# Where the row factor of the norm is applied in the input projection, and which engine computes the rests of its weights

### Which function is being tuned?

```python
D_MODEL, SEQ, DEPTH, DEC_BATCH, DEC_SEQ = 1024, 512, 2, 8, 8

def rmsnorm(x, w):
    xf = x.astype(jnp.float32)
    y = xf * lax.rsqrt(jnp.mean(xf * xf, axis=-1, keepdims=True) + RMS_EPS)
    return (y * w.astype(jnp.float32)).astype(x.dtype)

def layer(l, x, offset, st):
    ...
    xn = rmsnorm(x, norm_mix_w[l])
    cols = xn @ w_in[l]
    ml_c, rw_c, ns_c = split_cols(cols, (ML_COLS, RW_COLS, NSA_COLS))
    qk_pre, ml_v, ml_o, ml_i, ml_f = split_cols(ml_c, ...)
    qk, conv_new = causal_conv(qk_pre, conv0, ml_conv_w[l], ml_conv_b[l])
    ...
```

### Which lines change?

- The row factor 1/rms of the norm is no longer in the operand. The operand is x times the norm's weight, split into high and low; the factor is multiplied in where a finished piece is taken out of PSUM. That is done by VectorE, no longer by ScalarE.
- VectorE subtracts to get the rests of the weights of all pieces but the first two of a layer, in place of GpSimd.
- VectorE's other work in the stretch is cut into smaller parts and put between the pieces; some steps move to a later piece.
- In layer 0 the first weights, then x in four parts, come first of all loads. For layer 1, the operand, the squares and the first piece's weights are made during the last part of layer 0's feed-forward.
- Some small tensors get other places in memory; one vector of constants is wider by 8 columns, and a constant table of 256 columns is left out.

```diff
-        def norm_act(a, tag, rs, final=False):
...
-        def norm_dve(v, tag, rs, w, final=False):
...
+        def first_act(a):
+            ac = nc.scalar
+            proj_hi(a, 0, 0)
+            ac.wait_ge(S("g_vec"), 16)
             for k in range(KD):
...
+                if k % 2 == 0:
+                    ac.wait_ge(S(f"g_x{k // 2}"), 16)
+                a(ac.mul(XH[:, k, :], x[:, k, :], V("nmix", k)), S("first_hi"))
+                if k >= 4:
+                    first_square_act(a, k - 4)
+            proj_hi(a, 1, 0)
+            for k in range(4, KD):
+                first_square_act(a, k)
...
+        def next_act(a, c):
+            ac = nc.scalar
+            ac.wait_ge(S("ex_out_free"), FREE_OUT + KD + c + 1)
+            a(ac.mul(XH[:, c, :], x[:, c, :], V("nnext", c)), S("next_hi"))
+            if c >= 3:
+                ac.wait_ge(S("next_added"), c - 2)
+            a(ac.activation(sq3[:, c if c == 0 else 1 + (c - 1) % 2, :], x[:, c, :], ACT.Square), S("next_squares"))
+
+        def next_dve(v, c):
+            ve = nc.vector
+            ve.wait_ge(S("next_hi"), c + 1)
+            v(ve.scalar_tensor_tensor(XL[:, c, :], x[:, c, :], V("nnext", c), XH[:, c, :].bitcast(F32), ALU.mult, ALU.subtract))
+            if c:
+                ve.wait_ge(S("next_squares"), c + 1)
+                v(ve.tensor_tensor(sq3[:, 0, :], sq3[:, 0, :], sq3[:, 1 + (c - 1) % 2, :], ALU.add), S("next_added"))
...
+        def mix_norm_dve(v):
+            ve = nc.vector
+            ve.wait_ge(S("mix_norm_sum"), 1)
+            v(ve.tensor_scalar(halves(rstd), two(0), 1.0 / D, 1e-6, ALU.mult, ALU.add), S("mix_norm_mean"))
+            ve.wait_ge(S("mix_norm_root"), 1)
+            v(ve.reciprocal(rstd, rstd))
...
-        def proj_pool(g):
+        def proj_pool(g, l):
+            for c in range(l, 2):
+                nc.gpsimd.wait_ge(S("proj_hi"), c + 1 - l)
+                split_lo(g, c % 2, raw(c % 3, KD), KD, KD * P, S("proj_split"))
+
+        def proj_pe(l):
+            if l:
+                mix_norm_pe(l)
             for c in range(NCH):
-                nc.gpsimd.wait_ge(S("proj_hi"), c + 1)
-                split_lo(g, c % 2, raw(c % 3, KD), KD, KD * P, S("proj_split"))
...
+                if c >= 2:
+                    nc.tensor.wait_ge(S("proj_rest"), c - 1)
...
+        def evict_dve(v, p_):
+            ve = nc.vector
+            ve.wait_ge(S("proj_done"), p_ + 1)
...
+            if c < 4 or 8 <= c < 16:
+                pad, k, h = (qkpad, c, 3) if c < 4 else (rwpad, c - 8, 1)
+                v(ve.tensor_tensor(pad[:, k, h:h + HALF], bank(b, HALF), rstd[:, 0:HALF], ALU.mult))
+                v(ve.tensor_tensor(pad[:, k, h + HALF:h + SEQ], bank(b + 1, rest), rstd[:, HALF:SEQ], ALU.mult))
+                v(ve.tensor_tensor(pad_s(pad, k, h, h), s64, r64, ALU.mult), S("proj_out"))
...
+            else:
+                v(ve.tensor_tensor(halves(cols[:, c, :]), two(b), halves(rstd), ALU.mult), S("proj_out"))
+
+        def rest_dve(v, c, l):
+            nc.vector.wait_ge(S("proj_hi"), c + 1 - l)
+            v(nc.vector.tensor_tensor(part(c % 2, 1, KD, KD * P), raw(c % 3, KD), part(c % 2, 0, KD, KD * P).bitcast(F32),
+                                      ALU.subtract), S("proj_rest"))
...
+            mix_norm_dve(v)
+            evict_dve(v, 0)
+            rest_dve(v, 2, l)
             rows_first_dve(v)
+            evict_dve(v, 1)
+            rest_dve(v, 3, l)
+            pads()
+            evict_dve(v, 2)
+            rest_dve(v, 4, l)
             shift(0)
...
+            evict_dve(v, 7)
+            rest_dve(v, 9, l)
+            rows_fourth_dve(v)
+            evict_dve(v, 8)
+            rest_dve(v, 10, l)
             shift(4)
...
+            rw_key_lengths_dve(v, 0)
+            evict_dve(v, 14)
+            rest_dve(v, 16, l)
+            rw_key_lengths_dve(v, 1)
+            evict_dve(v, 15)
+            rest_dve(v, 17, l)
             conv(0)
...
+            evict_dve(v, 26)
...
             @block.sync
             def _(eng):
-                for k in range(2):
-                    eng.dma_start(x[:, 4 * k:4 * k + 4, :], A["x"][:, 4 * k:4 * k + 4, :]).then_inc(S(f"g_x{k}"), 16)
+                w_in_sp(0, 0)
+                eng.dma_start(vec, A["vec"][0]).then_inc(S("g_vec"), 16)
+                for k in range(4):
+                    eng.dma_start(x[:, 2 * k:2 * k + 2, :], A["x"][:, 2 * k:2 * k + 2, :]).then_inc(S(f"g_x{k}"), 16)
+                w_in_sp(0, 1)
                 eng.dma_start(tab[:, 0:CONSTS], A["tab"][:, 0:CONSTS]).then_inc(S("g_consts"), 16)
+                w_in_sp(0, 2)
```

More of the change, by code:

```diff
@@ L335, in build @@
         hsp = Space(h_buf, 0, 2560)
-        rstd = hsp.take(T)
-        ntmp = hsp.take(3, T)
+        sq3 = hsp.take(3, T)
+        rstd = rstd_buf[:, :]
         squares = cols_buf[:, 4 * T:(4 + KD) * T].rearrange("p (k t) -> p k t", t=T)
@@ L530, in meet, with first_square_act @@
             eng.wait_ge(S("phase_ended"), 3 * meets[who])
-        def norm_act(a, tag, rs, final=False):
+        def first_square_act(a, k):
+            if k >= 3:
+                nc.scalar.wait_ge(S("first_added"), k - 2)
+            a(nc.scalar.activation(sq3[:, k if k == 0 else 1 + (k - 1) % 2, :], x[:, k, :], ACT.Square), S("first_squares"))
+        def first_act(a):
             ac = nc.scalar
+            proj_hi(a, 0, 0)
+            ac.wait_ge(S("g_vec"), 16)
             for k in range(KD):
[L537 to L556, removed]
-        def norm_dve(v, tag, rs, w, final=False):
-            ve = nc.vector
[L560 to L575, removed]
@@ L579, in proj_sp @@
-        def proj_sp(l):
[L580 to L590, removed]
-                        for k in range(2):
[L592 to L595, removed]
@@ L597, in proj_hi, with first_dve @@
-        def proj_hi(a, c):
-            nc.scalar.wait_ge(S(f"w_in_{c % 3}"), 16 * (c // 3 + 1))
+                if k % 2 == 0:
[6 more added lines that the diff above has]
+                first_square_act(a, k)
+        def first_dve(v):
+            ve = nc.vector
+            ve.wait_ge(S("g_vec"), 16)
+            for k in range(KD):
+                ve.wait_ge(S("first_hi"), k + 1)
+                v(ve.scalar_tensor_tensor(XL[:, k, :], x[:, k, :], V("nmix", k), XH[:, k, :].bitcast(F32), ALU.mult, ALU.subtract),
+                  S("first_done"))
+                if k >= 5:
+                    first_add_dve(v, k - 4)
+            for k in range(4, KD):
+                first_add_dve(v, k)
@@ new lines, in proj_sp @@
+        def proj_sp(l):
+            for c in range(3, NCH):
+                if c == 3 and l:
+                    sync.dma_start(A["x1"], x).then_inc(S("proj_x_saved"), 16)
+                if c == 12:
+                    sync.wait_ge(S("rows_done"), 1)
+                    sync.wait_ge(S("m_out"), 1)
+                    for k in range(2):
+                        sync.dma_start(rw_w[:, k, :], A["lora"][2 * l + k]).then_inc(S("rw_w_in"), 16)
+                if c < 5:
+                    sync.wait_ge(S("proj_split"), c - 2 - l)
+                else:
+                    sync.wait_ge(S("proj_rest"), c - 4)
+                w_in_sp(l, c)
@@ L608, in proj_pe @@
-        def proj_pe():
-            for c in range(NCH):
-                nc.tensor.wait_ge(S("proj_split"), c + 1)
+            split_hi(a, c % 2, raw(c % 3, KD), KD, KD * P, S("next_w" if l and c == 0 else "proj_hi"))
+        def proj_pool(g, l):
[5 more added lines that the diff above has]
+                mix_norm_pe(l)
+            for c in range(NCH):
+                if c >= 2:
+                    nc.tensor.wait_ge(S("proj_rest"), c - 1)
+                elif c or l == 0:
+                    nc.tensor.wait_ge(S("proj_split"), c + 1 - l)
@@ L622, in proj_act @@
                 if p_ + 2 < NCH:
[L623 to L641, removed]
+                    proj_hi(a, p_ + 2, l)
+                if p_ == l == 0:
+                    mix_norm_act(a)
+                rows_act(a, p_ - 2)
                 rwprep_act(a, p_)
-                if p_ == 20:
+                if p_ == 23:
                     nc.scalar.wait_ge(S("conv_done"), 4)
@@ L650, in proj_dve @@
         def proj_dve(v, l):
             ve = nc.vector
[L652 to L659, removed]
@@ L663, in proj_dve, with pads @@
             v(ve.memset(u_h[:, :], 0.0))
+            def pads():
+                ve.wait_ge(S("small_in"), 32)
+                v(ve.memset(qkpad[:, :, 0:3], 0.0))
+                v(ve.memset(rwpad[:, :, 0:1], 0.0))
+                for c in range(4):
+                    v(ve.tensor_copy(pad_s(qkpad, c, 3, 0, 3),
+                                     state_in[:, ST_CONV + 24 * c:ST_CONV + 24 * c + 24].rearrange("p (b j) -> p b j", j=3)))
+                for c in range(8):
+                    v(ve.tensor_copy(pad_s(rwpad, c, 1, 0, 1),
```

(73 more changed lines are left out.)

194 lines of the change are left out of this document (126 added, 68 removed).

### What did one profiled run look like?

The page is one execution under the profiler, slowest core; times in us unless marked ns, Lnnn a source line. Parts: engine busy times, 40 slices in busy tenths (PEclk is TensorE's granted clock), DMA queues, the critical chain, the costliest instruction groups (busy, mean ns, idle before and its releaser), DMA issues.

```text
span 2785.8 us, 39760 instructions
## 1 busy us (share of the span) xinstructions
PE 2455.9 (88%) x15754; PEld 2089.9 (75%) x15754; DVE 1708.2 (61%) x2006; ACT 1128.0 (40%) x1370; POOL 386.0 (14%) x172
## 2 busy tenths in 40 slices
PE   6997788798999999979967977987799999999993
PEld 5996586434999999979946853456688888888882
DVE  6853765424544044078447575153698989989895
ACT  4442001453422122144410016332577777777773
POOL 2330001000333334223300010012000000000001
PEclk9997896796999999989969897968899999999997
DMA  4220311400223353122103134001999999999993
GB/s 152 80 63 16 130 54 44 159 23 27 81 84 101 112 159 95 39 99 80 55 16 130 54 103 121 16 31 56 392 419 396 375 388 376 386 374 391 381 373 111
DMA packets 117019, 455.75 MB, mean 164 GB/s; under 512 B 13090, under 2 KB 47778, under 8 KB 87138
## 3 DMA queue, kind: packets, MB, share of 16 engines
q1 hardware_dynamic: 111906, 435.39, 43.1%
q0 software_dynamic: 2624, 9.44, 1.0%
q10 hardware_dynamic: 2304, 8.39, 0.7%
HBM read 414.93 MB, written 42.95 MB: 164 GB/s over the span
## 4 chain that ended last, share of the span: by engine, by line
PE 79%; DVE 10%; ACT 4%; issue 2%; DMA 2%; POOL 1%; another core or an unknown queue 1%; SPq 0%; DVEq 0%; ACTq 0%; POOLq 0%; PEldq 0%
PE ps_buf L508 31%; PE ps_buf L2378 12%; PE ps_buf L2382 6%; PE ps_buf L2409 6%; PE ps_buf L1159 3%; PE ps_buf L2415 3%; PE ps_buf L1194 3%; ACT arena L1739 2%; PE ps_buf L1655 2%; PE ps_buf L1689 1%; PE ps_buf L1147 1%; PE ps_buf L1842 1%; PE ps_buf L2393 1%; PE ps_buf L1852 1%
## 5 line engine op out<-in xcount | busy, mean ns | idle before, releaser
L508 PE MATMUL ps_buf<-xh_buf,whl_buf 128*128 128x288 f32 x3392 | 614.3, 301 | 36.1 <-DVEq L159 31.9
L2500 DVE TENSOR_TENSOR ring_lo<-ring,high_buf 128x2048 fp32r<-128x2048 f32 (+2 forms) x288 | 594.6, 2109 | 51.9 <-ACT high_buf L2456 49.6
L2456 ACT CAST high_buf<-ring 128x2048 fp32r<-128x2048 f32 (+2 forms) x288 | 503.1, 1765 | 127.4 <-PE ps_buf L2382 68.9
L508 PEld LDWEIGHTS ps_buf<-xh_buf,whl_buf 128*128 128x128 f32 x3392 | 509.1, 191 | 47.8 <-issue 30.1
L496 POOL TENSOR_TENSOR whl_buf<-arena,whl_buf 128x1024 fp32r<-128x1024 f32 (+1 forms) x114 | 297.9, 2613 | 563.9 <-ACTq L159 563.2
L508 PE MATMUL ps_buf<-xl_buf,whl_buf 128*128 128x288 f32 x1696 | 369.5, 300 | 0.0
L493 ACT CAST whl_buf<-arena 128x1024 fp32r<-128x1024 f32 (+1 forms) x114 | 124.8, 1094 | 480.1 <-PE ps_buf L508 467.9
L2378 PE MATMUL ps_buf<-high_buf,xbh_buf 128*128 128x512 f32 (+1 forms) x768 | 289.8, 377 | 5.4 <-ACT high_buf L2456 5.4
L2378 PE MATMUL ps_buf<-high_buf,xbl_buf 128*128 128x512 f32 (+1 forms) x768 | 288.3, 375 | 0.0
L508 PEld LDWEIGHTS ps_buf<-xl_buf,whl_buf 128*128 128x128 f32 x1696 | 276.6, 192 | 0.0
L2382 PE MATMUL ps_buf<-ring_lo,xbh_buf 128*128 128x512 f32 (+1 forms) x768 | 196.1, 377 | 0.0
(11 more groups left out here) (538 smaller groups left out, 3582.9 us busy)
## 6 DMA issues: line engine op xcount, KB each, us to landing
ring<-d_moe_up SPq DMA_DIRECT2D x128, 1024.0 KB, 7.5
ring<-d_moe_dn SPq DMA_DIRECT2D x80, 1024.0 KB, 7.3
ring<-d_moe_up SPq DMA_DIRECT2D x64, 768.0 KB, 6.4
arena<-d_w_in SPq DMA_DIRECT2D x54, 512.0 KB, 3.6
arena<-d_w SPq DMA_DIRECT2D x44, 512.0 KB, 3.7
arena<-d_w SPq DMA_DIRECT2D x16, 704.0 KB, 4.1
arena<-d_pages_c SPq DMA_DIRECT2D x64, 128.0 KB, 2.1
cols_buf<-d_w_out SPq DMA_DIRECT2D x16, 512.0 KB, 3.7
```

The lines of the kernel that those rows point to most:

```text
L508: last = nc.tensor.matmul(ps_buf[0:rows, b + a_, 0:HALF], w, m[:, a_ * HALF:(a_ + 1) * HALF], start=start, stop=stop)
L2456: ac.copy(high_part(n), ring[:, 2048 * slot:2048 * slot + unit_cols(n % BLOCK_UNITS)])\
L2500: ve.tensor_tensor(low_part(n), ring[:, at:at + unit_cols(n % BLOCK_UNITS)], high_part(n).bitcast(F32), ALU.subtract).then_inc(S("moe_lo"), 1)
```

### How fast was the old version?

| of the profiled execution | |
|---|---|
| time of this execution | 2787.65 us |
| its span | 2785.8 us |
| TensorE matmul busy | 2455.9 us (88%) |
| VectorE busy | 1708.2 us (61%) |
| ScalarE busy | 1128.0 us (40%) |
| GpSimd busy | 386.0 us (14%) |
| chain that ended last, TensorE's share | 79% |
| of that, line 508 (the matmuls of the projection and of the dense feed-forward) | 31% |
| VectorE in the chain that ended last | 10% |

### What was predicted before the run?

Once running, the projection was taken as bound by TensorE, about 6.3 us a piece, with the norm's chain setting the end of the stretch before it. 17 + 16 - 4 = 29 us gained gave 2751 us, range 2730 to 2773 us.

### Faster or slower?

The kernel now needs 1.4% less time.

The changed kernel takes 2740.48 us (median of 4 runs, 2731.83 to 2750.38) against 2778.2 us before: a ratio of 0.9863, with a 95% interval of 0.9824 to 0.9901. Measured twice more beside the experiments it gave 0.9858 (0.9831 to 0.9885) and 0.9855 (0.9831 to 0.9879). The profiled execution took 2739.55 us, its span is 2737.7 us.

What follows compares the result with a forecast made beforehand.

Steps and rivals of the forecast that it cites:

- 17 + 16 - 4: Whole kernel: 17 us gained in layer 0, 16 us in layer 1, less 4 us for waits, giving 29 us.
- layer 0's term: Layer 0's projection: start near 11 us, some 170 matmuls by 40 us instead of 40, about 17 us gained.
- short wait: Layer 0's projection: after two pieces TensorE waits briefly for the row factor; no separate size given.
- The start of layer 1: Layer 1's projection: start near 1190 us, some 215 matmuls by 1220 us instead of 90, about 16 us gained.
- 5.0 us in a piece: VectorE in the projections: 7.1 us with eviction and rest, about 5.0 without GpSimd's hold-up, under TensorE's 6.3 us.
- 2.1 us: VectorE in each projection piece: one hit of waiting for GpSimd's subtract, 2.1 us, falls away.
- strongest counter-argument: Projections: GpSimd not the cause, VectorE needs 7.1 us a piece; 75 us lost against 33 gained, 2822 us; slower 0.07.
- TensorE's remaining waits for VectorE: Both projections: a few TensorE waits behind VectorE's longest parts, 4 us taken off the gain.

### Why was the prediction right?

The forecast was 2751 us with a range of 2730 to 2773 us, and 2740.48 us was measured, 38 us faster than before. The main cause is the one that was named: the norm's chain (squares, sum, root, reciprocal, scaling) no longer stands ahead of the two projections. The first product of layer 0 came at 13.3 us in place of 28.3 us, that of layer 1 came 5.7 us after the feed-forward in place of 23.0 us. Layer 0's projection ended at 207.7 us in place of 220.8 us, and the stretch from the end of the feed-forward to the end of layer 1's projection shrank from 216.3 to 193.4 us: 13.1 and 22.9 us of a difference of 38.3 us between the two spans. No run put the factor alone back into the operand; its share is what is left beside the parts that were put back, about 5 us in layer 0, where stages are good to 2 us, and 12 us in layer 1.

The difference was about 9 us larger than the forecast of 29 us. The two projections gave 36.0 us, with the waits for VectorE already in them, where 17 + 16 - 4 had been summed: 7 us more than forecast. The feed-forward, which the forecast left out, gave 5.6 us, and the other stages took 3.3 us back. That the total came so near is in part luck, since layer 0's term was too large and layer 1's too small.

- Layer 0's start was put at 17 us gained, with the first product near 11 us and 170 matmuls by 40 us. It came at 13.3 us, held by the load of the constants, and about 140 matmuls were done by 40 us. The sum was waited for after the first piece (2.9 us), and the stretch from 20 to 40 us had a granted clock of 0.83, part of it at the lower of TensorE's two levels (1.2 GHz, the other is 2.4 GHz). But in a second profile at the full clock from 19.8 us on the third piece began at 34.6 us too, in place of 34.8 us: VectorE's chain of sum, root, reciprocal, first eviction and rest set it, and the "short wait" for the row factor was too short. At the projection's end 13.1 us were left, so the term was 4 us too large; the later first product is 2.3 us of it. Half of what was left belongs to the new order of the loads: with the loads in the old order and all else as changed, the projection ended 6.7 us later (214.5 against 207.8 us).
- The start of layer 1 was put at 16 us, with the first product 13 us after the feed-forward. It came 5.7 us after the feed-forward's last matmul in place of 23.0 us, most of that the barrier of the layers (4.4 us). Measured 22.9 us: the term was 7 us too small, since the 13 us put between the feed-forward and the first product were 5.7 us. With the operand made only at the start of layer 1 the first product came as early (5.9 us), but the first piece then had to follow the eight chunks of the operand as ScalarE and VectorE made them: the stretch took 9.5 us more (202.9 against 193.4 us) and the kernel 2753.8 us, 13 us more. That is the share of making the operand ahead.
- VectorE was expected to need 5.0 us in a piece in spite of the evictions and rests, since it is no longer held up by GpSimd. In the stretch from 40 to 60 us, from which the forecast was made, it was 15.59 us busy of 20 with 155 matmuls, which is 4.8 us for the 48 of a piece. Over the 27 pieces of layer 0 it was 143.8 us, 5.3 us for a piece (126.2 us before): its other work fell by 36 us or 1.3 us for a piece, not 2.1 us, and the eviction of a whole piece and a rest cost 0.76 and 1.23 us (0.75 and 1.05 us forecast). TensorE still led. The reason was right: with GpSimd computing the rests again, VectorE's 512-column subtract took 1881 ns in place of 693 ns, and with VectorE and GpSimd both at work in every piece the time went to 2777.67 us, so the whole gain was lost. That also decides the strongest counter-argument, that the slow operations were not GpSimd's doing. (Its price was summed too low: 0.8 us on 54 pieces and as much again is 86 us, not 75 us.)
- But the move of the rests to VectorE is not what made the kernel faster. With the rests back on GpSimd alone it took 2734.71 us against 2740.72 us for the changed kernel beside it, ratios of 0.9835 and 0.9858 whose intervals overlap, with layer 1's projection 3 us shorter. What VectorE saves by not being held up, 36 us in a layer, it spends on the rests, 31 us.
- TensorE's remaining waits for VectorE were put at 4 us in both layers together. Apart from the wait for the sum, 2.9 us in layer 0 and 2.6 us in layer 1 were found, 5.5 us together.
- What the forecast lacked: the change also moves tensors in memory, and the 288-column matmuls run faster where they now lie. With nothing else changed, the kernel before took 0.9969 of its time (0.995 to 0.9987), 9 us less, and 5 to 6 us of that lie in a feed-forward that the change does not touch. In the changed kernel the feed-forward's 5.6 us are part of the 9 us by which the forecast was too cautious; the rest is mostly layer 1's start. With the weights and the low operand alone shifted back by 160 bytes in each partition the feed-forward returned to 485.3 us from 478.5 us, while the total rose by only 1 us (2740.65 against 2739.52 us). But these runs had a higher granted clock (0.918 in the mean against 0.912), and between runs of the same clock the shift costs about 12 us.

### What carries over to other kernels?

A normalising factor that is constant along the contraction can be multiplied into the product's output, and then neither the sum nor the root stands ahead of the matmuls; look at the stretch before the first product to see what that can be worth (here 28 us and 23 us of nearly idle TensorE, of which 13 and 23 us were won with the loads and the overlap that go with it). Before giving one engine another's work, look whether the two hold each other up: here VectorE with both jobs and GpSimd idle costs about the same as both sharing, and only both working in full is slow. When a change re-places tensors, compare a stage that it doesn't touch: its pace tells what the places are worth. When totals do not follow the stages, compare runs of the same granted clock.

### What did the runs show of the hardware that was not expected?

- The pace of gapless fp32 matmuls of 288 columns depends on where the weights and the low operand (with the blocks beside them) begin: 152 or 153 in 20 us at the old place, 153 to 155 after a shift of 160 bytes in each partition, all at a granted clock of 1.00 (feed-forward stage 484.4 to 485.5 us against 478.5 to 479.5 us, 13 profiles). Why is not known, and was not tried further.
- The Trainium skill, "SBUF — State Buffer", section "Who interferes with whom", says of the ports of SBUF that TensorE never waits on anyone. The matmuls show no wait at either place; whether their 1.4% longer pace at the old place is a wait inside them, no run here shows.
- The attention stages, which no kernel here changed, took 454 to 474 us, and their mean granted clock went with it (0.83 in the shortest, 0.79 in the longest). Totals of one kernel spread by up to 25 us, lower with a higher granted clock, and an effect of 5 us could be read from its stage but not from the total.
- Running TensorE further ahead at the start gave back most of what it won: 8 us at the third piece, 2.6 us at the end of the projection, since VectorE began on the finished pieces no earlier (32.4 against 32.0 us).
